# A memory plan with 27 instead of 21 slots for split weights, and a sigmoid by Ln and Exp, in a two-layer decoder kernel on eight cores

### What is the reference?

```python
for i in range(DEPTH):                       # DEPTH = 2, D_MODEL = 1024, D_FF = 2816
    h = rmsnorm(x, norm_mix[i])
    x = x + (mlstm_mixer(h, ...) if i % 2 == 0 else swa(h, ...))
    x = x + conv_glu(rmsnorm(x, norm_ffn[i]), conv_buf, ...)

def mlstm_mixer(h, C0, n0, m0, w_in, b_gates, head_norm, w_out):
    proj = h @ w_in                          # q, k: 4 heads x 128; v, o: 4 heads x 256; 8 gates
    ...
    hs, C, n, m = mlstm_chunkwise(q, k, v, logi, logf, C0, n0, m0)
    hn = hs * lax.rsqrt(jnp.mean(hs * hs, axis=-1, keepdims=True) + EPS)
    hn = hn.reshape(B, T, HV) * head_norm
    return (hn * jax.nn.sigmoid(o)) @ w_out, C, n, m

def conv_glu(h, conv_buf, w_up, conv_w, conv_b, w_down):
    up = h @ w_up
    g, u = up[..., :D_FF], up[..., D_FF:]
    gp = jnp.concatenate([conv_buf, g], axis=1)
    gc = conv_b
    for j in range(CONV_W):                  # CONV_W = 3
        gc = gc + conv_w[j] * gp[:, j:j + T]
    return (jax.nn.gelu(gc, approximate=False) * u) @ w_down, gp[:, T:]
```

### Which lines change?

The memory plan is made anew: 10 slots from the start, 4 more in the place of the input `xT` once its low parts are made (its window of 206 columns is copied to `xw` by GpSimd), and 13 more in two steps, the first 5 after the scores of all heads (from unit 38), the rest after the states of all heads (from unit 43). The squares of the norm get 3 buffers in place of 8, and their sums are taken between other matmuls. The places of the splits move with this. The sigmoid of the output gate, a VectorE reciprocal of 1 + Exp, becomes Exp(-Ln(1 + x)) on ScalarE, in two halves. Replacements of `RING + LATE` by `SLOTS` in the attention's splits are left out below.

```diff
...
-RING = 8
+RING = 10
+NXT = 4
 LATE = 13
+SLOTS = RING + NXT + LATE
+AFTER_SCORES, AFTER_HEADS = 38, 43
+NSQ = 3
 LAG = 2
-LEAD1 = 18
+LEAD1 = 24
...
-def slot(n):
-
-    i = n - SEG0["up0"]
-    return n % RING if i < 0 else i % (RING + LATE)
-
-
-def slot_before(n):
-
-    i = n - SEG0["up0"]
-    if n < RING or RING <= i < RING + LATE:
-        return None
-    return n - RING if i < RING else n - RING - LATE
+FRESH = {n: n for n in range(RING + NXT)}
+FRESH.update({AFTER_SCORES + i: RING + NXT + i for i in range(LATE)})
+SLOT, BEFORE, _n = [], [], 0
+for _unit in range(UNITS):
+    if _unit in FRESH:
+        SLOT.append(FRESH[_unit])
+        BEFORE.append(None)
+    else:
+        SLOT.append(SLOT[_n])
+        BEFORE.append(_n)
+        _n += 1
...
-        C = sb("C", [128, NCOL])
-        R4 = sb("R4", [4, NROW])
-        xT = sb("xT", [128, KD, T])
+        C = sb("C", [128, NKEEP])
+        xw = sb("xw", [128, KD, NW])
         stage = sb("stage", [128, STAGE, 1024])
-        wH = sb("wH", [128, RING, 1024], f16)
-        wL = sb("wL", [128, RING, 1024], f16)
+        wA = sb("wA", [128, RING, 2, 1024], f16)
+        start = ExitStack()
+        xT = sb("xT", [128, KD, T], into=start)
+        start.close()
+        wB = sb("wB", [128, 2 * KD * T], f16)
+        wB = wB[:, 0:NXT * 2048].rearrange("p (n a c) -> p n a c", n=NXT, a=2)
...
-        sq = sb("sq", [128, KD, NW])
+        sq = sb("sq", [128, NSQ, NW])
...
-        mem = ExitStack()
-        Cnew = sb("Cnew", [128, 2, MH, DA], into=mem)
-        mem.close()
-        hnH = sb("hnH", [128, KD, T], f16, into=ph)
...
+        mem = ExitStack()
+        Cnew = sb("Cnew", [128, 2, MH, DA], into=mem)
+        mem.close()
+        hnH = sb("hnH", [128, KD, T], f16, into=ph)
+        rows = ExitStack()
+        R4 = sb("R4", [4, NROW], into=rows)
+        rows.close()
+        bcm = sb("bcm", [128, 2, MH, NP], into=ph)
...
-        soft = ExitStack()
-        P = sb("P", [128, 2, 2 * QT, NP], into=soft)
-        PT = sb("PT", [128, KVH, 2, GQ * NQ], into=soft)
-        sqq = sb("sqq", [N1, D], into=soft)
-        rt = sb("rt", [128, 4, 128], into=soft)
-        soft.close()
-        hH = sb("hH", [128, KF, NW], f16, into=ph)
-        hL = sb("hL", [128, KF, NW], f16, into=ph)
-        G = sb("G", [128, 2, NP + 20], into=ph)
-        acc = sb("acc", [128, 3, NW], into=ph)
-        h32 = sb("h32", [128, 2, NW], into=ph)
-        ytmp = sb("ytmp", [128, 2, NW], into=ph)
+        wC = sb("wC", [128, LATE, 2, 1024], f16, into=ph)
...
-        wH2 = sb("wH2", [128, LATE, 1024], f16, into=ph)
-        wL2 = sb("wL2", [128, LATE, 1024], f16, into=ph)
+        soft = ExitStack()
+        P = sb("P", [128, 2, 2 * QT, NP], into=soft)
+        PT = sb("PT", [128, KVH, 2, GQ * NQ], into=soft)
+        sqq = sb("sqq", [N1, D], into=soft)
+        rt = sb("rt", [128, 4, 128], into=soft)
+        soft.close()
+        hH = sb("hH", [128, KF, NW], f16, into=ph)
+        hL = sb("hL", [128, KF, NW], f16, into=ph)
+        G = sb("G", [128, 2, NP + 20], into=ph)
+        acc = sb("acc", [128, 3, NW], into=ph)
+        h32 = sb("h32", [128, 2, NW], into=ph)
+        ytmp = sb("ytmp", [128, 2, NW], into=ph)
...
-            return RING - LAG + t // 3 if L == 0 else LEAD1 - t // 2
+            return 18 + t // 4 if L == 0 else LEAD1 - 3 * t // 4
 
         def down_lead(L, m):
-            return RING + 3 + m // 2 if L == 0 else RING
+            return 24 if L == 0 else 8
...
-                t = nc.tensor.matmul(PS[:, 7, 0:b - a], ones, sq[:, m, 0:b - a], start=m == 0, stop=m == KD - 1,
+                t = nc.tensor.matmul(PS[:, 7, 0:b - a], ones, sq[:, m % NSQ, 0:b - a], start=m == 0, stop=m == KD - 1,
                                      skip_group_check=True)
-                if m == KD - 1:
-                    t.then_inc(s["ss"], 1)
+                t.then_inc(s["ss"] if m == KD - 1 else s["sum"], 1)
...
+                    if L == 0 and m:
+                        norm_sum(1, m - 1)
...
+                for k in ((), (), (), (0,), (1,), (2,), (3,), (4,))[m]:
+                    norm_sum(0, k)
...
-                if u == 2:
-                    for m in range(KD):
-                        norm_sum(1, m)
+                if u == 1:
+                    norm_sum(1, KD - 1)
...
-                    if slot_before(n) is not None:
-                        act.wait_ge(unit_used, slot_before(n) + 1)
-                    elif n >= SEG0["up0"]:
-                        act.wait_ge(fm_free, KD)
+                    if BEFORE[n] is not None:
+                        act.wait_ge(unit_used, BEFORE[n] + 1)
+                    if n == RING:
+                        act.wait_ge(s["x_lo"], KD)
+                        act.wait_ge(s["xw"], 1)
+                    if n == AFTER_SCORES:
+                        act.wait_ge(s["h_s"], MH)
+                    if n == AFTER_HEADS:
+                        act.wait_ge(s["h_cs"], MH)
...
-            splits(3)
+            splits(4)
...
-            splits(SEG0["v"])
+            splits(SEG0["v"] + 6)
...
-            splits(SEG0["v"] + 4)
+            splits(SEG0["o"] + 2)
...
-            splits(SEG0["mout"] - 1)
+            splits(SEG0["mout"] + 4)
...
-            splits(SEG0["mout"] + RING - 1)
+            splits(SEG0["up0"] + 2)
             act.wait_ge(s["o_exp"], 1)
-            nc.scalar.activation(so[:, :, :], so[:, :, :], ACT.Exp).then_inc(s["o_exp"], 1)
+            link("A", act, nc.scalar.activation(so[:, :, :], so[:, :, :], ACT.Exp))
+
+            def sigmoid(half):
+                x = so[:, 4 * half:4 * half + 4, :]
+                link("A", act, nc.scalar.activation(x, x, ACT.Ln, bias=ones[:, 0:1]))
+                nc.scalar.activation(x, x, ACT.Exp, scale=-1.0).then_inc(s["so"], 1)
+
+            sigmoid(0)
...
+                splits(SEG0["up0"] + (4, 5, 7, 10)[h])
                 if h + 2 < MH:
                     exps(h + 2)
+                if h == 0:
+                    sigmoid(1)
+                splits(SEG0["up0"] + (5, 7, 9, 10)[h])
             high(MH - 1)
+            splits(AFTER_HEADS + 1)
...
-                splits(SEG0["mout"] + min(m, 2) + RING)
-            splits(SEG0["up0"] + 4)
+                if m in (1, 3):
+                    splits(AFTER_HEADS + 2 + m // 2)
+            splits(AFTER_HEADS + 6)
             ffn(0, NW, 0)
 
 
             act.preload_act_table_set("natural_log_exp_and_others")
-            splits(SEG0["kv"] + 1 + RING + LATE)
+            splits(SEG0["kv"] - 2 + SLOTS)
             norm_rstd(1)
+            splits(SEG0["kv"] + SLOTS)
...
-                splits(4 + h)
+                splits(5 + 2 * h)
...
-                splits(SEG0["v"] + h)
+                splits(SEG0["v"] + 4 + h)
...
-            splits(SEG0["v"] + 4)
+            splits(SEG0["o"] + 1)
...
-            def sigmoid(h):
-                nc.vector.reciprocal(so[:, 2 * h:2 * h + 2, :], so[:, 2 * h:2 * h + 2, :]).then_inc(s["so"], 1)
...
-            nc.vector.tensor_scalar(so[:, :, :], so[:, :, :], 88.0, None, ALU.min).then_inc(s["o_exp"], 1)
+            nc.vector.tensor_scalar(so[:, :, :], so[:, :, :], 43.0, None, ALU.min).then_inc(s["o_exp"], 1)
             weights(1)
-            dve.wait_ge(s["o_exp"], 2)
-            link("V", dve, nc.vector.tensor_scalar(so[:, :, :], so[:, :, :], 1.0, None, ALU.add))
-            sigmoid(0)
             for h in range(MH):
                 normaliser(h)
                 if h:
                     low(h - 1)
                 memories(h)
+                splits(SEG0["up0"] + (4, 5, 7, 9)[h])
                 gated(h)
                 if h + 2 < MH:
                     weights(h + 2)
-                if h + 1 < MH:
-                    sigmoid(h + 1)
-                    splits(SEG0["o"] + 5 + h + RING)
+                splits(SEG0["up0"] + (5, 6, 8, 10)[h])
             low(MH - 1)
+            splits(AFTER_HEADS)
...
-                    splits(SEG0["mout"] + m // 2 + RING)
+                    splits(AFTER_HEADS + 1 + m // 2)
                 if m:
                     norm_tile(0, m - 1)
             norm_tile(0, KD - 1)
-            splits(SEG0["up0"] + 4)
+            splits(AFTER_HEADS + 5)
             ffn(0, NP, 0)
 
 
-            splits(SEG0["kv"] + 1 + RING + LATE)
+            splits(SEG0["kv"] - 1 + SLOTS)
...
+            nc.gpsimd.tensor_copy(xw[:, :, :], xT[:, :, W0:T]).then_inc(s["xw"], 1)
+            pool.wait_ge(dMask, 16)
+            nc.gpsimd.tensor_copy(mask16[:, :], pmS[:, :]).then_inc(s["mask_in"], 1)
...
-            nc.gpsimd.tensor_copy(mask16[:, :], const("pmask"))
...
```

More of the change, by code:

```diff
@@ L98 @@
 NFIRST = COL["pd"][1]
+NKEEP = COL["smask"][1]
 ROW, NROW = offsets([("sel", MH * 128), ("gb", 2), ("m0", 1), ("keep", SEQ), ("absent", SEQ)])
@@ L130, in build @@
         Vc = sb("Vc", [128, KVH * HD])
-        xw = xT[:, :, W0:T]
+        mask16 = sb("mask16", [128, 2 * QT * NP], bf16)
         def const(name, rows=128):
@@ L161, in build @@
```

(68 more changed lines are left out.)

3 lines of the change are left out of this document (1 added, 2 removed).

### What did one profiled run look like?

The page is one execution under the profiler, slowest core; times in us unless marked ns, Lnnn a source line. Parts: engine busy times, 40 slices in busy tenths (PEclk is TensorE's granted clock), DMA queues, the critical chain, the costliest instruction groups (busy, mean ns, idle before and its releaser), DMA issues.

```text
span 490.7 us, 13496 instructions; the slowest of 8 cores (485.4 to 490.7 us)
## 1 busy us (share of the span) xinstructions
PE 438.1 (89%) x4795; PEld 369.7 (75%) x4795; DVE 371.1 (76%) x636; ACT 294.4 (60%) x520; POOL 101.1 (21%) x168
## 2 busy tenths in 40 slices
PE   0999999997998999999999999999875889678696
PEld 0789544477875799999999999995444778578596
DVE  2864928348677556899999988788678686999877
ACT  3834251126344258777877766677557496888763
POOL 1010000020000001455555450000100002868500
PEclk9999999998999999999999999999885598998879
DMA  7997603915302226899999969999815686999994
GB/s 197 319 308 239 181 1 88 297 44 144 116 1 85 76 98 174 231 286 304 293 281 286 295 183 290 295 287 323 299 43 172 201 239 168 278 307 320 294 278 152
DMA packets 29801, 103.94 MB, mean 212 GB/s; under 512 B 4453, under 2 KB 4869, under 8 KB 29480
## 3 DMA queue, kind: packets, MB, share of 16 engines
q1 hardware_dynamic: 29240, 101.26, 68.3%
q0 software_dynamic: 496, 1.83, 1.0%
HBM read 101.19 MB, written 2.13 MB: 211 GB/s over the span
## 4 chain that ended last, share of the span: by engine, by line
PE 76%; issue 7%; DVE 6%; DMA 5%; ACT 5%; SPq 1%; DVEq 0%; ACTq 0%; POOL 0%; POOLq 0%
PE PS L320 51%; PE PS L412 9%; DMA stage<-in_w 3%; DMA xT<-in_x 3%; PE PS L637 3%; DVE wL L988 2%; PE PS L497 2%; ACT wH L737 2%; PE PS L406 2%; PE PS L499 1%; PE PS L365 1%; PE PS L458 1%; PE PS L687 1%; PE PS L698 1%; PE PS L487 1%
## 5 line engine op out<-in xcount | busy, mean ns | idle before, releaser
L988 DVE SCALAR_TENSOR_TENSOR wL<-stage,wH 128x1024 f16<-128x1024 f32 x184 | 221.2, 1223 | 27.9 <-ACT wH L737 17.1
L737 ACT ACTIVATE wH<-stage 128x1024 f16<-128x1024 f32 x184 | 188.9, 1045 | 58.8 <-DMA stage<-in_w 25.9
L320 PE MATMUL PS<-zH,wH 128*128 128x206 f16 (+1 forms) x704 | 133.8, 231 | 12.9 <-issue 8.3
L320 PE MATMUL PS<-zH,wL 128*128 128x206 f16 (+1 forms) x704 | 133.1, 231 | 0.0
L320 PE MATMUL PS<-zL,wH 128*128 128x206 f16 (+1 forms) x704 | 133.1, 230 | 0.0
L320 PEld LDWEIGHTS PS<-zH,wH 128*128 128x128 f16 x704 | 71.5, 102 | 14.9 <-issue 14.5
L320 PEld LDWEIGHTS PS<-zL,wH 128*128 128x128 f16 x704 | 71.8, 102 | 0.6
L320 PEld LDWEIGHTS PS<-zH,wL 128*128 128x128 f16 x704 | 71.2, 101 | 0.0
L320 PE MATMUL PS<-hH,wH 128*128 128x206 f16 (+1 forms) x352 | 66.1, 230 | 4.9 <-POOL hL L1473 3.0
L320 PE MATMUL PS<-hH,wL 128*128 128x206 f16 (+1 forms) x352 | 65.8, 229 | 1.4 <-issue 1.4
L320 PE MATMUL PS<-hL,wH 128*128 128x206 f16 (+1 forms) x352 | 65.7, 229 | 0.0
(11 more groups left out here) (288 smaller groups left out, 726.8 us busy)
## 6 DMA issues: line engine op xcount, KB each, us to landing
stage<-in_w SPq DMA_DIRECT2D x184, 512.0 KB, 6.3
xT<-in_x SPq DMA_DIRECT2D x3, 522.0 KB, 11.6
C<-in_cols SPq DMA_DIRECT2D x1, 1082.5 KB, 14.9
out_mem<-Cnew POOLq DMA_DIRECT2D x1, 1028.0 KB, 4.3
xT<-in_x SPq DMA_DIRECT2D x2, 261.0 KB, 7.7
C<-in_mem SPq DMA_DIRECT2D x1, 514.0 KB, 20.0
out_y<-xT SPq DMA_DIRECT2D x8, 37.0 KB, 3.3
gwS<-in_gw SPq DMA_DIRECT2D x1, 256.0 KB, 13.2
```

The lines of the kernel that those rows point to most:

```text
L320: m = nc.tensor.matmul(o, unit(a, n)[:, 128 * j:128 * (j + 1)], x, start=first and k == ks[0] and i == 0, stop=last and k == ks[-1] and i ...
L737: nc.scalar.activation(unit(0, n), stage[:, n % STAGE, :], ACT.Copy, scale=WSCALE).then_inc(hi_ready, 1)
L988: stt(out=unit(1, n), in0=stage[:, n % STAGE, :], scalar=WSCALE, in1=unit(0, n), op0=ALU.mult, op1=ALU.subtract).then_inc(lo_ready, 1)
```

### How fast was the old version?

| what | value |
|---|---|
| time, three runs | 494.75 us median (493.74 to 547.9) |
| the profiled execution's own time | 492.5 us |
| its span on the slowest core | 490.7 us (cores 485.4 to 490.7) |
| PE busy | 438.1 us (89%) |
| VectorE (DVE) busy | 371.1 us (76%) |
| ScalarE (ACT) busy | 294.4 us (60%) |
| GpSimd (POOL) busy | 101.1 us (21%) |
| DMA | 103.94 MB, mean 212 GB/s |
| the 184 splits on VectorE | 221.2 us, 1223 ns each |
| the 184 splits on ScalarE | 188.9 us, 1045 ns each |

### What happened to the run time?

Run time went down by 1.4%.

The changed kernel takes 487.21 us (median of 4 runs, 484.95 to 492.72) against 494.25 us (median of 4). The ratio is 0.9855 with a 95% interval of 0.9824 to 0.9886: 7.0 us less, 1.5%.

What follows compares the result with a forecast made beforehand. The prediction took VectorE and the weight stream together to hold the second up projection. Gains of 8 us there, 3 at the turn to attention and 1 in the heads made 12 off 494.75: 482.5 us, between 473 and 491.

Steps and rivals of the forecast that it cites:

- the likeliest case by the forecast: Whole kernel: faster by over 2%, chance 0.60, against 0.35 for within 2% and 0.05 for slower.
- The first term: Second feed-forward's up projection: six units loaded and split earlier, 10.4 us off the stream, 7.3 off VectorE, counted as 8 us.
- The step that failed: Second up projection: earlier supply shortens the end by 8 us, as 8.2 us of ScalarE's waits end with a transfer.
- The turn: First block to attention: a lead of 24 units and sums taken earlier gain 3 us; PE idled 3.1 us.
- The heads: mLSTM heads: reciprocals take 10.9 us off VectorE, five splits add 6.1, ScalarE gets 3.2 more; 1 us gained.
- The way that was named to the other side: Head loop: eight splits stretch every head by 2.5 us and VectorE's other work eats the lead; 500 us.

### Why was the prediction nearly right, and where it was not?

Forecast were 482.5 us, in a range of 473 to 491, as the sum of three gains: 8 us in the second feed-forward, 3 us at the turn from the first block to attention, 1 us in the mLSTM's heads. Measured were 487.21 us, 7.0 us less than before. The direction held and the time lies in the range, but the likeliest case by the forecast, faster by over 2% (0.60), did not come; 1.5% is in the second (0.35). The first term was a half to two thirds of its forecast size, the second was earned and partly given back, the third had the wrong sign. (494.75 - 12 is 482.75; the sum was rounded down.)

**The cause of the gain is the six slots.** With 21 slots, and everything else as changed, the kernel took 494.8 us (one time; 492.1 for the kernel before on that chip) in place of 487.2 (494.25), and the second feed-forward, from its first gate row to the end, 88.5 us in place of 81.7 (median core; as a mean over the cores 88.8 in place of 80.4). Everything else in the change cancels out: before the first gate row of that stage the kernels before and after are level, 402.5 and 402.4 us.

**The second feed-forward, 8 us forecast, 3.9 us found in the median core, 5.6 us as a mean over the cores.** The prediction took six units off the weight stream (10.4 us) and off VectorE (7.3 us), and counted about their smaller value as the gain. The supply did come as forecast: with 27 slots and the lead shrinking as it did before, the last load was issued 60.4 us after the first gate row in place of 71.1, 10.7 us sooner.

The step that failed is from supply to end. The prediction took the stream, together with VectorE, to hold the up projection, and read 8.2 us of ScalarE's waits for transfers as waits there. In the kernel before none of them is. In its slowest core these are all of ScalarE's waits from 402 to 457 us, the up projection (total us, times, longest), and then its waits for transfers from 455 us to the end (total us, times):

```profile
ACT acc L863 <- DVE h L1218: 8.8, 9, 2.3
ACT acc L863 <- POOL G L1480: 2.4, 2, 1.5
```

```profile
  DMA stage<-in_w: 6.7, 8
```

The other 1.5 us lie ahead of 345 us. So within this stage loads that run ahead have waits to remove only in the down projection. With 27 slots and the lead shrinking as before the up projection took the same 52.6 us as with 21, since as many splits (28) stood in VectorE's program between its rows, and the end moved by 3.6 us, from 85.6 to 82.0 us after the first gate row (4.2 as a mean), all of it behind the up projection. The changed kernel also lets the lead of the splits shrink faster through the up projection, by three quarters of a unit per pair of tiles in place of half a unit. This new slope moves five splits behind the up projection, which gains 4.8 us (52.6 to 47.8), while the rest loses 4.5 (29.4 to 33.9); as a mean the slope gains 1.4 us in all (81.8 to 80.4). So slots and slope together gave 85.6 - 81.7 = 3.9 us, or 86.0 - 80.4 = 5.6. With 21 slots the same slope costs 2.9 us (85.6 to 88.5; mean 2.8), as it puts off loads that the end waits for.

Nor does VectorE alone hold the up projection. With the low parts of its weights formed for half of the columns only, it took 47.4 us in place of 47.8, and TensorE filled it: 37.9 us busy and 9.7 us idle with no event in the profile that ended the wait (no releaser). With half of each weight loaded it took 46.9; that idle time fell to 0.3 us, VectorE was busy 43.0 us and TensorE waited 5.5 us for it. So the loads do cost something there, in TensorE's gaps and not as weights that come late.

**The turn, 3 us forecast, 2.9 us found, and 1.3 us given back.** In the kernel before, the chain that ended last has this wait for a transfer ahead of the turn (slowest core; start, us):

```profile
336.00 7.36 DMA stage<-in_w
```

It is gone: after the change that chain holds nothing but TensorE's work from 330 to 347 us, and the query products begin 1.5 us sooner though the mLSTM ended 1.4 us later. What was left out of the sum: the change places four splits, not two, between the queries' norm and the first row maximum. That is a chain of short dependent steps, and VectorE's 2.35 us there became 4.62. With two of them put before the turn, where VectorE waits 3.1 us for TensorE in the kernel after, attention took 41.4 us in place of 43.4.

**The heads, 1 us gained forecast, 0.9 us lost found, and 0.5 us ahead of them.** The sigmoid on ScalarE is worth about 2.8 us there: with the reciprocals put back alone, the heads took 40.3 us in place of 37.5 on the same four cores. Then the five further splits have cost about 2.8 + 0.9 = 3.7 us; this is worked out and was not run alone. The prediction set 10.9 us less of VectorE against 6.1 us more, and so sized a stage of short dependent steps by one engine's sum of work; a split also takes 1.04 us of ScalarE there. The Trainium skill, "ScalarE: Activation LUTs", "Rules for kernel authors", advises one table set for Exp and Ln; here Exp, Ln and Exp start at 132.70, 134.37 and 135.45 us with no table load between them, so the trace agrees. The Exp of 1.58 us was there before; Ln and the second Exp add 3.7 us to ScalarE, where the prediction had 3.2.

The way that was named to the other side, 500 us by heads stretched by 2.5 us each, did not come: the four of them together lost 0.9 us.

The sum of what was found, 3.9 + 2.9 - 1.3 - 0.9 - 0.5 = 4.1 us, is the gain of the median core in the profiled executions (4.0). With 5.6 in place of 3.9 it is 5.8, where the mean of the cores gained 5.3 and the slowest core of these executions 5.9. The metric's 7.0 is over all executions; the distance from the median core to the slowest one varies between executions of one kernel by 3 us (1.1 to 4.2), so the last one or two microseconds cannot be put to a cause.

### What carries over to other kernels?

When buffers are added so that a transfer runs ahead, the earlier transfer is a bound on the gain and not the gain: look what the stage waits for once the data is there, and what the stage behind it needs. Work that is prepared ahead has to be done by someone: place it where the engine idles by the trace, never between the short dependent steps of a softmax or a norm, where each piece counts nearly in full (here 2.0 us for two splits of 1.2). To find the stage that a transfer holds, look where waits end with one, and not where the transfer engines are full. And sweep the buffer count and the rule that spends the lead together; here the new rule cost 2.9 us at 21 slots and nothing at 27 (as means over the cores, it cost 2.8 and gained 1.4).

### What did the runs show that was not expected?

Two limits can be so even that each hides the other: half of VectorE's split work, or half of the bytes, taken away, leaves the same 47 us of up projection.

A full weight stream costs TensorE time even when no weight is late. From 395 to 490 us TensorE has gaps of over 1 us for which the profile names no releaser: 39 in the kernel before over its eight cores, 27 in the kernel after, 42 with half of the low parts, and none with half of each weight loaded. There are 193 in the kernels tried other than that with the reciprocals put back, and every one of them has a packet of the DMA queue that carries instructions within it or ending at most 0.5 us ahead of it; if the packets are shifted in time by up to 20 us, half of the gaps do. That TensorE waits there for its instructions, which stand behind weights, is what this points to; no run took the instructions' transfers away.

A split of 512 columns takes 683 to 822 ns where one of 1024 takes 1217, so that halving a VectorE instruction saved 0.4 to 0.5 us of 1.2. Tile `stage` of the kernel with half of the low parts, core 1, from 403 to 451 us, has these rows:

```profile
L1028 DVE SCALAR_TENSOR_TENSOR wC<-stage,wC x13: 683/818/821, 409.7 to 432.2; 128x512 f16<-128x512 f32 x13
...
L1028 DVE SCALAR_TENSOR_TENSOR wA<-stage,wA x7: 684/685/822, 403.2 to 450.3; 128x512 f16<-128x512 f32 x7
...
L1028 DVE SCALAR_TENSOR_TENSOR wB<-stage,wB x4: 683/684/685, 434.3 to 438.7; 128x512 f16<-128x512 f32 x4
```
